# Key slots kept in a weight ring, work rows that share buffers, and gain rows loaded earlier

### What does this kernel compute?

```python
h = rmsnorm(x, g_mix_pre)                       # x: 1 x 1024 x 1024, f32
z = h @ w_in                                    # fq fk fv flog | sq sk sv | mq | glog
y_fox = fox_attention(fq, fk, fv, log_sigmoid(flog + b_fgate)) @ w_o_fox   # 8 heads x 64, all keys
y_swa = swa_sink_attention(rope(sq), rope(sk), sv, sinks) @ w_o_swa        # 8 heads, 2 kv heads
y_mem = memory_cross_attention(mq, rmsnorm(mem, g_mem), w_mem_kv) @ w_o_mem  # 4 heads x 128, 256 keys
gates = sigmoid(glog + b_branch)                # 3 x 1024 columns
merged = gates[0] * y_fox + gates[1] * y_swa + gates[2] * y_mem
x = x + rmsnorm(merged @ w_out, g_mix_post)
a, c = split(rmsnorm(x, g_ffn_pre) @ w_ffn_in)  # 2 x 2816 columns
x = x + rmsnorm((silu(a) * c) @ w_ffn_out, g_ffn_post)
```

### What was edited?

The four loads are asked for within the ninth unit's pieces (`u == 9`, after the second piece and later). Their rows lie where `fq_hi`, `key_bias` and others of the fox queries lay. `x1` now shares the memory of `term`, `x1g` that of `merged`, `part` that of `x_gained`. No key slot leaves the ring, and the six head slots open at pieces 61 to 66.

```diff
-KEYS_UNTIL = {"gains": 50, "products": 60}
-HEADS_FROM = (58, 59, 60, 61, 62, 63)
+HEADS_FROM = (61, 62, 63, 64, 65, 66)
...
-        for n, piece in enumerate(gates[5][1:]):
-            self.put(piece)
-            self.add("load_gain", n)
+        self.put_all(gates[5][1:])
...
+            if u == 9 and n >= 1:
+                self.add("load_gain", n - 1)
...
-    follows = {RAW_SLOTS + head: "gains" if head in (0, 4, 5, 6) else "products" for head in range(HEADS)}
...
             at = ring.pop(0)
-            if at in follows and item[0] == "w" and item[1] >= KEYS_UNTIL[follows[at]]:
-                at = None
...
+    queries = ExitStack()
+    rstd_rows = sb("rstd_rows", [P, S], on=queries)
+    key_bias = sb("key_bias", [P, S], F32R, on=queries)
+    sel = sb("sel", [P, HEADS, P], F32R, on=queries)
+    q_nat = sb("q_nat", [P, HALF], on=queries)
+    fq_hi = sb("fq_hi", [P, HEADS, P], F32R, on=queries)
+    fq_lo = sb("fq_lo", [P, 4, P], F32R, on=queries)
+    k_raw = sb("k_raw", [P, 2, HALF], on=queries)
...
+    queries.close()
+    gains = sb("gains", [P, 3, D])
+    gain_both, x_gained, x_own = (sb(n, [P, D]) for n in ("gain_both", "x_gained", "x_own"))
...
-    x_own, x1, part, x1g = (sb(n, [P, D], on=room2) for n in ("x_own", "x1", "part", "x1g"))
-    gains = sb("gains", [P, 3, D], on=room2)
-    gain_both = sb("gain_both", [P, D], on=room2)
-    x_gained = part
+    x1, x1g = term[:].rearrange("p a n -> p (a n)"), merged
+    part = x_gained
...
                 if n == 0:
-                    act.wait_ge(*closed("gains"))
+                    act.wait_ge(scored, len(UNITS) - 2)
+                    act.wait_ge(km_lo_done, 2)
+                    act.wait_ge(turned, made("mq"))
                     act.dma_start(x_own[:], d["x_rows"][0]).then_inc(x_own_loaded, 16)
...
                 act.wait_ge(*used(w))
-                act.wait_ge(*closed("products"))
                 act.activation(x1[:, HALF * h:HALF * (h + 1)], bank(g), ACT.Square,
...
                 pool.wait_ge(gains_loaded, 48)
-                pool.wait_ge(*closed("products"))
```

### Where does the old version spend its time?

How to read it: one execution, slowest core, us unless ns; L and a number is a source line. 1 busy time by engine, 2 the same in 40 slices (tenths; PEclk the granted TensorE clock), 3 DMA queues, 4 the chain that set the end, 5 groups by cost and what they waited for, 6 DMA issues and landing times.

```text
span 401.9 us, 4851 instructions; the slowest of 8 cores (395.8 to 401.9 us)
## 1 busy us (share of the span) xinstructions
PE 373.1 (93%) x1734; PEld 295.4 (73%) x1734; DVE 312.8 (78%) x349; ACT 249.9 (62%) x356; POOL 95.0 (24%) x76
## 2 busy tenths in 40 slices
PE   6699999999999989999998899978979999999974
PEld 6588778888888668777777688845767888888853
DVE  2667423756777987998699999959998999899873
ACT  1578433736537646356765988635667776778761
POOL 2388100000041741311535100136363000000001
PEclk9699999999999989999999999996989999999999
DMA  7999410830241893345646689999988999999951
GB/s 186 337 335 331 167 55 0 261 106 0 104 158 58 272 293 110 110 147 173 201 144 206 182 229 328 253 318 329 317 311 284 303 337 335 343 316 330 333 192 52
DMA packets 25544, 88.91 MB, mean 221 GB/s; under 512 B 2984, under 2 KB 3240, under 8 KB 25512
## 3 DMA queue, kind: packets, MB, share of 16 engines
q1 hardware_dynamic: 23616, 84.42, 65.2%
q10 hardware_dynamic: 1904, 4.18, 3.8%
HBM read 88.06 MB, written 0.52 MB: 220 GB/s over the span
## 4 chain that ended last, share of the span: by engine, by line
PE 42%; DVE 24%; DMA 15%; ACT 8%; issue 7%; POOL 2%; SPq 0%; DVEq 0%; POOLq 0%; ACTq 0%
DVE w_lo L963 13%; DMA raw<-in_weights 8%; DMA raw_heads<-in_weights 7%; PE acc L388 5%; PE acc L389 5%; PE acc L390 5%; PE acc L1435 4%; PE acc L1441 4%; PE acc L1438 4%; PE turn_ps L1507 3%; ACT w_hi L741 3%; DVE fk L1037 2%; ACT fk L826 2%; PE pv_ps L1385 2%; PE wide L1417 2%
## 5 line engine op out<-in xcount | busy, mean ns | idle before, releaser
L963 DVE TENSOR_TENSOR w_lo<-raw,w_hi 128x1024 fp32r<-128x1024 f32 x72 | 103.7, 1468 | 14.3 <-ACT w_hi L741 13.7
L741 ACT ACTIVATE w_hi<-raw 128x1024 fp32r<-128x1024 f32 x74 | 75.6, 1056 | 12.6 <-DMA raw<-in_weights 11.6
L963 DVE TENSOR_TENSOR w_lo<-raw_heads,w_hi 128x1024 fp32r<-128x1024 f32 x46 | 56.1, 1256 | 6.2 <-ACT w_hi L741 5.5
L741 ACT ACTIVATE w_hi<-raw_heads 128x1024 fp32r<-128x1024 f32 x47 | 47.5, 1053 | 8.8 <-DMA raw_heads<-in_weights 8.2
L388 PE MATMUL acc<-w_hi,xg 128*128 128x512 f32 (+1 forms) x80 | 31.1, 388 | 6.3 <-DVE w_lo L963 6.3
L1294 POOL TENSOR_TENSOR prob<-prob,inv 128x1024 f32<-128x1024 f32 x11 | 20.9, 1896 | 54.5 <-DVE inv L1089 54.5
L389 PE MATMUL acc<-w_lo,xg 128*128 128x512 f32 (+1 forms) x80 | 30.8, 385 | 0.0
L390 PE MATMUL acc<-w_hi,xg 128*128 128x512 f32 (+1 forms) x80 | 30.8, 384 | 0.0
L963 DVE TENSOR_TENSOR w_lo<-raw_keys,w_hi 128x1024 fp32r<-128x1024 f32 x18 | 28.7, 1614 | 1.8 <-ACT w_hi L741 1.8
L1435 PE MATMUL acc<-w_hi,hT_hi 128*128 128x512 f32 x88 | 29.2, 414 | 0.0
L1441 PE MATMUL acc<-w_lo,hT_hi 128*128 128x512 f32 x88 | 28.1, 401 | 0.0
(11 more groups left out here) (232 smaller groups left out, 861.7 us busy)
## 6 DMA issues: line engine op xcount, KB each, us to landing
raw<-in_weights SPq DMA_DIRECT2D x74, 512.0 KB, 8.7
raw_heads<-in_weights SPq DMA_DIRECT2D x47, 512.0 KB, 11.4
raw_keys<-in_weights SPq DMA_DIRECT2D x19, 512.0 KB, 5.2
raw<-in_x_rows SPq DMA_DIRECT2D x8, 512.0 KB, 13.0
x_in<-in_x_blocks SPq DMA_DIRECT2D x6, 512.0 KB, 13.4
gate_bias<-in_b_branch ACTq DMA_DIRECT2D x6, 256.0 KB, 6.4
x_in<-in_x_blocks SPq DMA_DIRECT2D x4, 256.0 KB, 10.0
raw<-in_mem_rows SPq DMA_DIRECT2D x2, 512.0 KB, 5.9
```

The source lines that it names most:

```text
L741: act.activation(out, in_, ACT.Copy).then_inc(signal, 1)
L963: dve.tensor_tensor(out, whole, f32(high), ALU.subtract).then_inc(signal, 1)
```

### What were the times without the change?

| | |
|---|---|
| time, median of 3 runs | 407.99 us (406.74 to 408.74) |
| profiled execution: span of the slowest core (core 2) | 401.9 us |
| spans of the eight cores | 395.8 to 401.9 us |
| PE busy | 373.1 us (93%) |
| DVE busy | 312.8 us (78%) |
| ACT busy | 249.9 us (62%) |
| POOL busy | 95.0 us (24%) |
| moved by DMA | 88.91 MB, mean 221 GB/s |

### What happened to the run time?

Change in run time: -1.2%.

| | before | after |
|---|---|---|
| median, first comparison | 407.37 us (403.59 to 408.74, 4 runs) | 400.73 us (400.14 to 401.69, 4 runs) |
| ratio | | 0.988, 95% interval 0.9842 to 0.9918 |
| profiled execution, slowest core | 401.9 us (core 2) | 398.5 us (core 0) |
| spans of the eight cores | 395.8 to 401.9 us | 395.5 to 398.5 us |

What follows compares the result with a forecast made beforehand. DMA was taken as the limit from 245 us to the last weights. DMA ending 9 to 12 us earlier and a stall giving at most 10 us, some of it staying, were taken as 8 us: 400.0 us, range 396.5 to 404.0.

Steps and rivals of the forecast that it cites:

- The part on DMA: From 245 us to the last weights: DMA is the limit, and with four loads moved and 19 slots ends 9 to 12 us earlier.
- the full stretch: 245 to 300 us, DMA busy 0.98 to 1.03; moving four 512 KB loads out frees 2.1 MB, 6.4 us at 330 GB/s.
- the ring of 19 slots: Weight slots, 19 instead of 11: pieces from number 50 on asked for up to four earlier, 2 to 3 us more free DMA time.
- the dip at 300 to 320 us: DMA busy only 0.90 there; 19 slots instead of 11 would fill it, 2 us.
- The part on the stall before merged1: TensorE at 265 to 283 us waits for split weights whose raw pieces landed late; about 10 us lost, the most it can give.
- wout's three pieces: 4.2 us in which GpSimd's gain products, run earlier and before the (1,1) merge, would hide.
- two prices: Stall at 265 to 283 us, at most 10 us, and the tail's wait for DMA; both have to move, 8 us taken.
- a tail: End of the FFN: TensorE and DMA both full, the last pieces' copies wait for DMA until 388.68 us, 13.2 us before the end.
- The rival: Moved loads delay weights and gate biases at 205 to 230 us, deeper queue only lengthens landings: about 411 us; slower 0.03.

### Why was the prediction right in its time and only half right in its reasons?

**Main cause of the gain: the end of the FFN no longer waits for DMA.** In this kernel all eight cores stream weights at about 330 GB/s from 245 us on, about 1.6 us for a 512 KB piece, while TensorE uses one up in 1.4 us (six matmuls, whose pairs start 0.47 us apart); so the FFN lives on the lead that DMA has when it starts. With both parts of the change undone the FFN took 85.4 us and its last products 5.6 us; after the change they take 82.7 and 4.6 us, 3.7 us less, and the FFN is the same on every core to 0.04 us. DMA had moved 3.0 MB more by 320 us than with both parts undone (43.38 against 40.35 MB in the mean of the cores), which is 9 us of transfer. The mean span of the cores fell by 4.5 us between these two (402.2 to 397.7 us), so the end of the FFN is most of it. The 3.7 us are rather an upper value, as the profiled execution with both parts undone took 407.8 us, more than its median of 406.7; against the profiled execution of before, at the low end of its kernel's times, the FFN is 1.3 us shorter. A second, smaller cause is that weights no longer come late before merged1, of which more below. The Trainium skill, page "HBM Reference", section "Specifications (TRN2)", puts a core's share of the memory bandwidth at about 358 GB/s; the traces of before and after show 306 to 340 GB/s as the cores' mean in the stretches from 230 to 380 us with DMA busy 0.99 or more, somewhat below it.

**The part on DMA was right in its mechanism.** The prediction said that the four loads would leave the full stretch, that the ring of 19 slots would ask earlier and fill the dip at 300 to 320 us, and that DMA would end 9 to 12 us earlier. The last weights landed 7.6 us earlier than in the trace of before (386.4 to 378.8 us in the mean of the cores) and 10.4 us earlier than with both parts undone (389.2 us), so the forecast was somewhat too large for the trace that it was read from. The loads were asked for from 213 us on core 0, in place of the 205 us forecast, and landed by 226.5 us. The prediction did not say how much each part does. With the loads put back late and the ring deep the kernel took 403.3 us, with the shallow ring and early loads 404.7 us, with both undone 406.7 us, and with both in place 400.5 us. The larger ring is likely the larger cause. The lead that the early loads give is kept only with it: with 11 slots their 2.0 MB are gone by 320 us, as DMA falls to 0.78 busy from 280 to 300 us, and the FFN is as long as with both parts undone (85.5 and 85.4 us).

**The part on the stall before merged1 was mostly wrong.** Merged1 is the second half of the merged rows; TensorE transposes it when the wo products are nearly done. The prediction took 10 us lost at 265 to 283 us for the price of late weights (it counted 16 pairs of matmuls in that stretch, its timeline has 17, which makes 9.6 us), and let that stall give up to 10 us of the gain. From the first wo product to the transpose of merged1 the cores needed 28.5 us before and 28.1 us after, in the mean, although the weights were now there in time. The waits that the trace showed were two kinds. The one behind w_hi (ScalarE's rounded copy of a piece) was a late piece and did go. Pieces came late on every core before, but between the two transposes TensorE itself waited behind w_hi on only two of the eight, one of them the slowest core, whose trace the prediction read. There the part was not empty: that core needed 30.8 us before, and the slowest core after needs 28.1 us. The waits behind w_lo (the rest that VectorE takes) were the larger kind, 1.6 to 4.0 us on every core before, and went from 2.7 us in the mean to 3.5 us after, so they are VectorE's: GpSimd's two gain products (3.39 and 3.36 us) run just then, and two w_lo beside them take 6.14 instead of 2.34 us. With the products cut to eight columns the stretch between the two transposes fell from 13.8 to 9.84 us and the kernel to 397.5 us. With both parts undone and the products cut the stretch was 11.4 us in the mean, so late weights alone were worth 1.6 us there; with the products in, they lay largely under the same stall (14.3 against 13.8 us). The Trainium skill, page "SBUF — State Buffer", section "SBUF: two separate sides", says that a VectorE operation with two SBUF inputs contends with a GpSimd operation that reads SBUF for a shared pair of ports, which one of them holds for a whole instruction. The trace agrees: 3.07 us for a w_lo beside a product, 1.17 us without, both as half of a pair. The times in it also fit operations that take turns: a w_lo begun at 269.78 us ends at 272.6 us, 1.1 us after GpSimd's first product ended at 271.52 us, the next w_lo at 275.92 us, 1.1 us after the second product's end at 274.83 us, and VectorE's merge product of 0.68 us, which has one input in SBUF, kept its 0.68 us beside GpSimd.

**The step that failed** was to read the whole stall as late weights. The prediction said of the products only that they run earlier and have wout's three pieces "to hide in". They do not hold up the merge, which still waits 2.4 us for VectorE's term after them; their price is what they do to w_lo on the other engine. The trace of before had it on the same core: two w_lo took 5.44 us from 271.45 us on, beside products of 2.36 and 3.37 us.

**Why the time still came out.** The estimate was 8 us from two prices, of which one (10 us at most) moved by 0.4 us in the mean and 2.8 us on the slowest core. The other, a tail that TensorE can use only down to its own 82.7 us, was likely worth more than the profiled execution showed, since that one stood at the low end of that kernel's times: its FFN took 84.0 us, and with both parts undone it took 85.4 us. The measured gain is 5 to 6.6 us, so 8 us was too much. That 400.7 us came so near the 400.0 us predicted is in part luck.

**The loads cost nothing where they went.** The rival, that they delay weights and gate biases at 205 to 230 us, did not come up: from the fourth unit's scores to wo the cores took 98.89 us before and 98.94 us after.

### What carries over to other kernels?

When a stream of weights is the limit at the end, add up what it has moved by the time the last stage starts: both earlier transfers and more slots raise that lead, and here the slots decided whether a lead was kept over a stretch in which little was consumed. A wait with two possible releasers has to be read by the engine that released it: what waits for a split (w_lo) and what waits for a landed piece (w_hi) have different cures. Before work on GpSimd is counted as hidden, look at how long VectorE's operations beside it take.

### What was not expected of the hardware?

The w_lo of 128x1024 has several durations in one kernel: 1.17 us with GpSimd idle (half of a pair), 2.32 us where it began beside the merge's sum (2.15 us on GpSimd), and 3.07 us, again half of a pair, beside the two products. GpSimd's product of the gains itself took 2.36 us in the profile of before, where VectorE had nothing to do when it began, and 3.39 us after. Behind waits of 1.4 and 2.1 us TensorE's next products start 0.86 us a pair apart instead of 0.46, with the granted clock at 0.50 (1.2 GHz) from 276 to 281 us, so the waits cost more than their own length: with the products cut the waits behind w_lo fell by 2.9 us (3.5 to 0.6), a wait of 0.7 us for the merge appeared on the core read, and the stretch between the two transposes still fell by 4.0 us.
